# Reordering the weight splits, mask fills and convolution taps around the forgetting attention of a two-block transformer kernel

### What does this kernel compute?

```python
def hybrid_mixer(h, w_in, b_forget, conv_w, conv_b, conv_ln_g, conv_ln_b, w_out):
    z = h @ w_in                                   # a, g, q, k, v, f_logit
    ...
    u = a * jax.nn.sigmoid(g)
    u = causal_depthwise_conv(u, conv_w, conv_b)   # 31 taps, 512 channels
    u = jax.nn.silu(layer_norm(u, conv_ln_g, conv_ln_b))
    log_f = jax.nn.log_sigmoid((f_logit + b_forget).astype(jnp.float32))
    ...
    att = forgetting_attention(q.reshape(shp), k.reshape(shp), v.reshape(shp), log_f)
    return jnp.concatenate([u, att], axis=-1) @ w_out

# forgetting_attention, per block of 128 queries
logits = logits + cum[:, :, q0:kl, None] - cum[:, :, None, :kl]
p = jax.nn.softmax(jnp.where(mask, logits, NEG_INF), axis=-1)
outs.append(jnp.einsum("bhqk,bkhd->bqhd", p.astype(vb.dtype), vb))

# first_block, after the mixer
mem_n = rms_norm(mem, norm_memkv[l])
y = memory_cross_attention(h, mem_n, w_mq[l], w_mk[l], w_mv[l], w_mo[l])
```

### Which lines change?

The order of work in several engines' programs is changed, and the arithmetic stays the same. On GpSimd the fills of `QKB`, `QS` and `KS` move behind `gate(1)` and the low part of chunk 5, taps 1 to 4 move ahead of the low part of chunk 6, that of chunk 10 ahead of taps 20 to 24, and that of chunk 12 ahead of the channel sums; the low parts of three chunks (the two of `w_mk`, the first of `w_out`) are no longer written in pieces. SyncE loads chunk 7 behind the twenty row copies instead of ahead of them. On VectorE the log of the forget gate comes ahead of the first convolution gate, and eight more taps run ahead of the first head's maxima. ScalarE's tap products are regrouped. TensorE spreads the memory's norm (`mr`) in head 0 on a bank of the heads, ScalarE copies it to a new tile `MRS` behind `fox_high(0)`, and the loop over heads is rewritten with other banks.

```diff
@@ -81,7 +81,7 @@
 
-PIECES = {*CH["win_qk"][1:], *CH["w_mk"], CH["w_out"][0], CH["w_up"][2], CH["w_mq"][1], CH["w_mo"][0], CH["hy_o"][0], *THIRD}
+PIECES = {*CH["win_qk"][1:], CH["w_up"][2], CH["w_mq"][1], CH["w_mo"][0], CH["hy_o"][0], *THIRD}
 
@@ -372,6 +372,7 @@
         MX = sb("MX", 16 + 8 * (CH["w_mk"][1] % 2), [128, 8, 256])
+        MRS = sb("MRS", 37, [128, 256])
         TP = [sb(f"TP{i}", A + k, [128, 512])[:] for i, k in enumerate((109, 111, 113, 115))]
@@ -874,43 +875,40 @@
-            for h in range(6):
+            for h in range(8):
                 fox_t(h, here)
+                if h < 5:
+                    on(there[2])
+                    qk_steps(h + 3, 0, 3)
+                if h == 5:
+                    mem_k(0, (0, 1), 0, 3, (c0, c1))
+                if h < 7:
+                    fox_s(h + 1, (there[0], there[1], here[0]))
...
+                fox_pv(h, here[1])
+                if h == 0:
+                    on(here[2])
+                    spread("mr", slot=28, nb=2)
                 if h == 3:
                     close("co", 0)
                     close("co", 1)
-                    on(c1)
-                    spread("mr", slot=28, nb=2)
...
-                if h < 5:
-                    on(there[2])
-                    qk_steps(h + 3, 0, 3)
-                else:
-                    mem_k(0, (0, 1), 0, 3, (c1, there[2]))
-                fox_s(h + 1, (there[0], there[1], here[0]))
...
                     on(c0)
                     total("cmu", ap=DG[:], need=("cacc", 3))
...
-            fox_t(6, here)
-            last = (there[2], there[1], c0)
-            fox_s(7, last)
...
-            out_first(last[0:2])
@@ -920,6 +918,7 @@
 
+            out_first(here[0:2])
             gemm("wo", CH["w_out"][1:], 8, 2, cat_tile, lambda k: ("cat", k), base=2, head=False)
@@ -1528,8 +1527,8 @@
             gate(2)
+            products(0, 4)
             weights(6)
-            products(0, 4)
             gate(3)
@@ -1553,17 +1552,17 @@
             qk_high(1)
+            products(13, 14)
+            weights(9)
+            products(15, 16)
             root(("ms",), 24, "eps6", 2)
-            weights(9)
-            products(13, 14)
             for b in range(4):
...
                 if b < 3:
-                    products(15 + b, 15 + b)
+                    products(17 + b, 17 + b)
             act.act(SM[:, 255:256], par("one"), ACT.Exp)
-            products(18, 20)
 
@@ -1630,8 +1629,8 @@
             qk_high(2)
-            products(21, 22)
             weights(10)
+            products(20, 22)
             for h in range(8):
@@ -1659,6 +1658,9 @@
                 fox_high(h)
+                if h == 0:
+                    act.wait_ge(*at("mr"))
+                    act.copy(MRS[:], bank("mr")[:, 0:256]).then_inc(*out(("mrs",), ("free", "mr")))
                 if h == 2:
@@ -2238,12 +2240,11 @@
                 *out(("bias",), ("free", "eb")))
-            def log_gate():
-                dve.wait_ge(*at("fz"))
-                dve.ts(SM[:, 96:128], SM[:, 32:64], 0.0, None, ALU.min).then_inc(*out())
-                dve.wait_ge(*now(dve_tile))
-                dve.wait_ge(*at("ln"))
-                dve.tt(SM[:, 128:160], SM[:, 96:128], SM[:, 64:96], ALU.subtract).then_inc(*out(("lf",)))
+            dve.wait_ge(*at("fz"))
+            dve.ts(SM[:, 96:128], SM[:, 32:64], 0.0, None, ALU.min).then_inc(*out())
+            dve.wait_ge(*now(dve_tile))
+            dve.wait_ge(*at("ln"))
+            dve.tt(SM[:, 128:160], SM[:, 96:128], SM[:, 64:96], ALU.subtract).then_inc(*out(("lf",)))
 
@@ -2281,8 +2282,6 @@
                     *out(("gz", j), ("free", "ag", 2 * j)))
-                if j == 0:
-                    log_gate()
                 convolve(6, j - 1)
@@ -2312,12 +2311,12 @@
             qk_out(1)
-            convolve(10, 3)
+            convolve(20, 3)
             for b in range(4):
...
                         ALU.subtract).then_inc(*out(("vv", b), ("free", "v", b)))
-                convolve((3, 3, 2, 3)[b], 3)
+                convolve((3, 3, 3, 0)[b], 3)
             inverse(("ms",), 24, [("col", "mr")], 2)
@@ -2352,11 +2351,11 @@
                 for k in range(first, last + 1):
-                    dve.wait_ge(*at("mr"))
+                    dve.wait_ge(*at("mrs"))
                     dve.wait_ge(*at("mem_"))
                     vacant("mn", k)
-                    dve.stt(tmp("mn", k)[:, 0:256], MX[:, k, :], par("g_memkv", k), bank("mr")[:, 0:256],
-                            ALU.mult, ALU.mult).then_inc(*out(("mnt", k), *[("free", "mr")] * (k == 7)))
+                    dve.stt(tmp("mn", k)[:, 0:256], MX[:, k, :], par("g_memkv", k), MRS[:], ALU.mult,
+                            ALU.mult).then_inc(*out(("mnt", k)))
 
@@ -2395,8 +2394,8 @@
                     qk_out(h + 3, (5, 5, 200, 0, 0)[h])
-                if h in (4, 5):
-                    centred(2 * h - 8, 2 * h - 7)
+                if h == 4:
+                    centred(0, 3)
                 if h == 6:
@@ -3056,7 +3055,8 @@
             gate(0)
-            pool.wait_ge(*at("w_used", 2))
+            gate(1)
+            weights(5)
             for k in range(28, 36):
@@ -3100,11 +3100,9 @@
 
-            gate(1)
-            weights(5)
             gate(2)
+            taps(1, 4)
             weights(6)
-            taps(1, 4)
             gate(3)
@@ -3116,8 +3114,9 @@
             weights(9)
-            taps(13, 24)
+            taps(13, 19)
             weights(10)
+            taps(20, 24)
             twins(2)
@@ -3127,12 +3126,12 @@
             twins(5)
+            weights(12)
             for j in range(1, 4):
...
                 pool.tt(DG[:], CO[:, 0, :] if j == 1 else DG[:], CO[:, j, :], ALU.add).then_inc(*out(("cacc", j)))
-            weights(12)
 
@@ -3347,7 +3346,7 @@
             load("tri", DG[:], t["consts"][:, 256:768])
-            weights(6, 7)
+            weights(6)
             sp.wait_ge(*at("nhi"))
@@ -3358,7 +3357,7 @@
                     *up(land["augs"], ("augs",), by=16))
-            weights(*range(8, 13))
+            weights(*range(7, 13))
             sp.wait_ge(*at("w_high", 11))
```

More of the change, by code:

```diff
@@ L876, in tensor_program @@
             here, there = [g0, g1, v1], [v0, v2, v3]
-            for h in range(6):
+            for h in range(8):
                 fox_t(h, here)
+                if h < 5:
[5 more added lines that the diff above has]
+                    fox_s(h + 1, (there[0], there[1], here[0]))
+                if h < 5:
+                    qk_steps(h + 3, 4, 7)
+                if h == 5:
+                    mem_k(0, (0, 1), 4, 7)
+                if h == 6:
+                    on(there[2])
+                    column_sum([(("cq2",), CO2[:, j, :], ("csq", j), None, ("cq2",) if j == 3 else None)
+                                for j in range(4)])
+                    mem_k(1, (0,), 0, 7, (here[2],))
+                if h == 7:
+                    mem_k(1, (1,), 0, 2, (c0,))
+                    on(c1)
+                    spread("crs", slot=20)
+                    mem_k(1, (1,), 3, 7)
+                fox_pv(h, here[1])
+                if h == 0:
+                    on(here[2])
+                    spread("mr", slot=28, nb=2)
                 if h == 3:
```

### What does the profiler show before the change?

How to read it: one execution, slowest core, us unless ns; L and a number is a source line. 1 busy time by engine, 2 the same in 40 slices (tenths; PEclk the granted TensorE clock), 3 DMA queues, 4 the chain that set the end, 5 groups by cost and what they waited for, 6 DMA issues and landing times.

```text
span 2085.4 us, 23731 instructions
## 1 busy us (share of the span) xinstructions
PE 2009.2 (96%) x9691; PEld 1672.7 (80%) x9691; DVE 1271.7 (61%) x1568; ACT 858.6 (41%) x1250; POOL 983.8 (47%) x486
## 2 busy tenths in 40 slices
PE   7999999899999999999999999999998999999997
PEld 5777888788888877887888888878887888888886
DVE  8678727452344445562777775455579667777643
ACT  5847764621122235773433333242322244333322
POOL 5578554453444333113444444345667644444443
PEclk9999999999999999999999999999999999999999
DMA  6422123112222221021122222224222312223221
GB/s 206 176 104 81 62 82 115 67 61 101 101 88 95 101 98 44 22 71 61 61 101 101 96 88 100 101 81 171 82 71 101 122 66 96 101 101 101 82 101 41
DMA packets 35040, 193.00 MB, mean 93 GB/s; under 512 B 4399, under 2 KB 4991, under 8 KB 15412
## 3 DMA queue, kind: packets, MB, share of 16 engines
q1 hardware_dynamic: 34932, 191.49, 26.2%
HBM read 177.77 MB, written 13.64 MB: 92 GB/s over the span
## 4 chain that ended last, share of the span: by engine, by line
PE 81%; DVE 10%; ACT 4%; POOL 3%; issue 1%; DMA 0%; ACTq 0%; SPq 0%; DVEq 0%; POOLq 0%
PE ps L159 77%; PE ps L158 4%; DVE TMP L182 1%; POOL WL L182 1%; DVE X L182 1%; DVE ps L194 1%; DVE X L194 1%; PE ps L167 1%; DVE YL L182 1%; POOL YF L182 1%; ACT WH L175 0%; DVE VG L182 0%; ACT PM L173 0%; DVE HL L194 0%; POOL CO L182 0%
## 5 line engine op out<-in xcount | busy, mean ns | idle before, releaser
L182 POOL TENSOR_TENSOR WL<-W,WH 128x2048 fp32r<-128x2048 f32 (+3 forms) x172 | 648.3, 3776 | 867.2 <-ACT WH L175 863.7
L159 PE MATMUL ps<-HH,WL 128*128 128x512 f32 (+1 forms) x1392 | 539.1, 387 | 17.1 <-DVE HL L194 7.9
L159 PE MATMUL ps<-HL,WH 128*128 128x512 f32 (+1 forms) x1392 | 532.4, 382 | 0.0
L159 PE MATMUL ps<-HH,WH 128*128 128x512 f32 (+1 forms) x1392 | 532.4, 382 | 0.0
L175 ACT ACTIVATE WH<-W 128x2048 fp32r<-128x2048 f32 (+2 forms) x144 | 267.6, 1858 | 312.9 <-PE ps L159 312.9
L159 PEld LDWEIGHTS ps<-HH,WL 128*128 128x128 f32 x1392 | 262.2, 188 | 76.1 <-DVE HL L194 9.9
L159 PEld LDWEIGHTS ps<-HH,WH 128*128 128x128 f32 x1392 | 262.1, 188 | 51.6
L159 PEld LDWEIGHTS ps<-HL,WH 128*128 128x128 f32 x1392 | 262.3, 188 | 49.5 <-issue 0.2
L182 DVE TENSOR_TENSOR MRL<-MID,MRH 128x512 fp32r<-128x512 f32 x76 | 177.4, 2366 | 162.3 <-ACT MRH L175 162.3
L159 PE MATMUL ps<-MRH,WL 128*128 128x512 f32 x608 | 238.1, 392 | 3.3 <-ACT PAD L175 2.2
L159 PE MATMUL ps<-MRH,WH 128*128 128x512 f32 x608 | 236.7, 389 | 0.0
(11 more groups left out here) (368 smaller groups left out, 3317.1 us busy)
## 6 DMA issues: line engine op xcount, KB each, us to landing
W<-in_up SPq DMA_DIRECT2D x44, 1024.0 KB, 4.8
W<-in_down SPq DMA_DIRECT2D x22, 1024.0 KB, 4.8
W<-in_w_up SPq DMA_DIRECT2D x16, 1024.0 KB, 4.8
W<-in_w_down SPq DMA_DIRECT2D x16, 1024.0 KB, 4.8
W<-in_hy_in SPq DMA_DIRECT2D x12, 1024.0 KB, 4.9
kd<-STG SPq DMA_DIRECT2D x36, 256.0 KB, 2.0
KB<-kd SPq DMA_DIRECT2D x8, 1024.0 KB, 5.3
W<-in_win_ag SPq DMA_DIRECT2D x4, 1024.0 KB, 5.2
```

What stands on the lines that cost most here:

```text
L159: return self.eng.matmul(out, lhs, rhs, start=start, stop=stop)
L182: return QUIET if self.eng is None else self.eng.tensor_tensor(out, a, b, op)
```

### How long did it take before?

| what | value |
|---|---|
| median of three runs | 2088.96 us |
| profiled execution | 2087.23 us, span 2085.4 us |
| TensorE busy | 2009.2 us, 96% of the span |
| VectorE busy | 1271.7 us, 61% |
| GpSimd busy | 983.8 us, 47% |
| ScalarE busy | 858.6 us, 41% |
| chain that ended last | TensorE 81%, VectorE 10%, ScalarE 4%, GpSimd 3% |
| TensorE busy, 122 to 157 us | 34.15 of 35.00 us |
| TensorE busy, 187 to 227 us | 34.69 of 40.00 us |
| load of a 1 MB `w_in` chunk for v, issue to landing | 4.9 us |
| ScalarE high part of one chunk | about 1.9 us |

### What was expected?

The prediction took TensorE to bound this stretch, with only 11.6 us of waits between 100 and 340 us. Its terms summed as 4.7 + 3.5 + 1 - 3.1 - 0.6 = +5.5 us, giving 2094.5 us, range 2089 to 2100.

### Did it help?

Slower: a run takes 1.3% more time than it did.

The changed kernel takes 2115.45 us (median of four runs, 2115.23 to 2115.92) against 2088.68 us: ratio 1.013, 95% interval 1.0112 to 1.0147. The profiled execution has a span of 2114.4 us against 2085.4, 29.0 us more.

What follows compares the result with a forecast made beforehand.

Steps and rivals of the forecast that it cites:

- what the eight taps cost: VectorE ahead of the first head's maxima: eight more taps of 0.67 us, with late mask rows 3 to 4 us at head 0.
- the late mask rows: Head 0: mask rows that come late, costing 3 to 4 us together with VectorE's eight more taps.
- 4.7 + 3.5: TensorE's loss at the values, waiting for chunk 7 (4.7 us), plus eight taps and late mask rows at head 0 (3.5).
- The late fills: GpSimd's fills end near 137 us, delaying SyncE's row copies and chunk 7 to near 161 us; TensorE loses about 4.7 us.
- the early log of the forget gate: It delays a bank of TensorE, putting the low part of chunk 5 about 1.5 us later on GpSimd.
- The memory norm's spread: TensorE: the norm's spread no longer waits for the convolution's bank, a gain of 3.1 us.
- The wait of 1.5 us for the low part of chunk 10: GpSimd: that low part comes ahead of five taps, relieving a wait of 1.5 us; the sum has a term of -0.6.
- the sum: Total of the forecast's losses and gains: 4.7 + 3.5 + 1 - 3.1 - 0.6 = +5.5 us.
- the bank of the memory norm: This bank is freed behind GpSimd's tap 24, costing about 1 us.
- The strongest counter-case: TensorE's later waits swallow its delay, early taps relieving VectorE in heads 1 to 3; only gains remain: 2085 us.

### Why the direction was right and the size wrong

The forecast was slower by 5.5 us, to 2094.5 us; measured were 2115.45 us, 26.8 us slower than before, outside the range of 2089 to 2100.

- **Main cause of the measured outcome.** The change lets VectorE take eight convolution taps before the first head's maxima. VectorE works in program order, so the tap that adds GpSimd's partial sum (tap 25 of channel group 1) came ahead of the low part of head 2's queries instead of two projections later. GpSimd's tap 24 was not done: it ended at 212.97 us instead of 197.66, and GpSimd itself had stood 9.74 us for ScalarE's high part of chunk 10, whose low part the new order puts ahead of the last taps. So VectorE stood 12.69 us, and TensorE, which needed the bank that this low part frees, waited 13.0 us. With only the tap counts put back, so that these eight taps again stand behind the first head's maxima, the kernel took 2105.69 us, 9.8 us less, the most that any single part gave back; with only the tap counts changed in the kernel before, it took 7.8 us more. The Trainium skill, page "TensorE: Matmul & The Clock Gate", section "Architectural detail: the array is 16× 32×32, not 1× 128×128", says "ACT/DVE are strict FIFO"; this trace agrees, with 12.69 us of VectorE idle while the scaled queries, and from 199.43 us their high part, lay ready behind the tap.

- **The step that failed: what the eight taps cost.** The forecast priced them by their duration, 0.67 us each, as delay at head 0: 3 to 4 us together with the late mask rows. It did not ask which tap VectorE would then meet next, and on whom that one waits; that wait was 13.0 us on TensorE. The time at head 0 came out near the forecast, 9.7 us late against 4.7 + 3.5 = 8.2, but by luck: with the tap counts put back, head 0 began as late as with them changed, as VectorE then waited for ScalarE's high parts of the values, and no wait for the mask rows shows. The price by duration fits only the kernel before, where the tap counts alone brought head 0 from 187.22 to 191.14 us.

- **The late fills: right in time and size, only in part in the path.** The forecast had chunk 7, the first of the values' weights, ready near 161 us and TensorE 4.7 us late at the values; it was ready at 162.0, and TensorE 5.8 us late. But TensorE waited only 0.56 us for that chunk. Most of the rest it had lost before: 1.5 us for a bank that the early log of the forget gate held, as forecast, 2.10 us for the low part of chunk 6, done at 148.75 us behind the late fills and four taps, and the half clock behind that wait; the forecast had neither of the last two. In the run with only the tap counts put back the clock stayed at 1.00 behind the same wait, TensorE waited 2.29 us for chunk 7 instead, and the values began at 161.82 us all the same, so the chunk does set their start. With the fills and that load put back the kernel took 2109.81 us, 5.6 us less, and the wait for chunk 6 was gone. The stand at tap 25 stayed at 13.32 us, so lateness from the fills did not cause it.

- **The gains came, and were lost again beside them.** The memory norm's spread no longer waited 3.1 us for the convolution's bank. The wait of 1.5 us for the low part of chunk 10 is gone too (the sum counted 0.6 us of it without saying why), but not by that part's new place: it ended at 206.40 us, 3.8 us later than before, TensorE came to its products only at 225.76, and the wait stayed away when the old order around that chunk was put back. About 1 us had been forecast for the bank of the memory norm; no such wait showed behind the long one, 0.4 us with the tap counts put back. The new loop put the memory keys into the bank of the channel mean, a wait of 4.8 us that the forecast did not have; with the old banks the kernel took 2108.75 us, 6.7 us less. And the low part of chunk 12, moved ahead of GpSimd's channel sums, is followed by a wait of 2.3 us for those sums: the trace shows them from 254.22 to 258.49 us and TensorE at 258.55; that this order is the cause was not shown by a run.

- **The term that was missing: the clock.** Time was lost not only where TensorE waited: the same matmuls took 8.4 us longer in the stretch from 95 us to the first product behind the first chunk of `w_out`, 195.14 us for 186.76, at a mean granted clock of 0.92 for 0.98. Behind the 13.0 us wait the granted clock was 0.50 for about 5 us, and behind the 4.8 us wait for about as long. So a wait can cost more than its length: with the old banks this stretch had 3.7 us less waiting and 1.3 us less matmul time. The Trainium skill, same page, section "HAM oscillation — how this bites in real kernels", describes how a wait lets the clock fall and the next work starts at the low one; the trace agrees for the 13.0 us wait, 1.00 before it and 0.50 behind it.

- **The strongest counter-case did not come.** The forecast's other side was that later waits swallow the delay, to 2085 us. Instead TensorE's idle time in that stretch grew from 10.9 to 30.4 us.

- **What stays open.** With the tap counts, the fills and the banks all put back the kernel still took 2096.31 us, 0.23 to 0.45% over the kernel before, spread over waits of 3 us and less and over slower matmuls. One of those waits is the 1.7 us (0.2 before) for the bank that the early log of the gate holds; which of the remaining edits makes the others was not taken apart.

### What carries over to other kernels?

When work is moved forward on an engine that runs in order, find the first instruction in its new stream that waits for another engine, and when that other engine will be done; everything behind it inherits the wait, however short the moved work is. Give a PSUM bank to a new tenant only after asking who frees it last, and read a wait's named releaser against the time at which it really ended. Price a TensorE wait with the slow matmuls that can follow it: here 19.4 us more waiting came with 8.4 us more matmul time.

### What did the runs show of the hardware that was not expected?

The clock fell behind short waits too, but not each time: after the change a wait of 2.10 us ended at 148.85 us, and the granted clock was 0.50 from 150.0 to 152.5 us; with only the tap counts put back the same wait of 2.08 us ended at 148.38 us, and the clock stayed at 1.00 until the next wait. In the kernel before, a wait of 1.25 us ended at 187.22 us, and the clock was 0.50 from 189.0 to 190.5 us. After the change VectorE's clamp of the forget gate, 128x32 elements, was on record for 2.17 us from 108.23 to 110.40 us, while GpSimd ran a low part until 110.36; before the change the same operation, issued later, took 0.77 us and ended at 109.73 us, with GpSimd's low part ending at 109.69. In both it ended within 0.04 us of GpSimd's operation. The Trainium skill, page "Trainium Architecture — The Big Picture", section "What this means for kernel authors", has VectorE and GpSimd share a pair of ports under an exclusive lock; these two rows agree with that, and no run here isolated it.
